# Two PSUM banks for the halves of a chunk's decays, two instead of three for the dense products

### What is the reference?

```python
seg = acs_t[..., :, None] - acs_t[..., None, :]
Lmat = jnp.where(mask, jnp.exp(jnp.where(mask, seg, 0.0)), 0.0)        # the decays
CB = jnp.einsum('bcqgn,bckgn->bcgqk', Cc, Bc)
y_diag = jnp.einsum('bcgqk,bcgrqk,bckgrp->bcqgrp', CB, Lmat, xdt)
states = jnp.einsum('bckgn,bckgr,bckgrp->bcgrpn', Bc, decay_out, xdt)  # the product of the new state
y_off = jnp.einsum('bcqgn,bcgrpn,bcqgr->bcqgrp', Cc, h_prev, jnp.exp(acs))
```

### What does the change do?

The decays get a second bank: the first half of a chunk's decays goes to bank 4, the second half to bank 2. While the sixteen slots are issued, the dense products take only the banks 0 and 1 in turn; in seams and merges they keep 0, 1 and 2. The bank of the new state (`SR`) is not touched: the bank that is shared is one of the dense ones. All other uses of `MMR` in `claim` become `dense()` in the same way as those shown.

```diff
-    MMR, TRR, ER, SR, YR, OR = (0, 1, 2), (3,), (4,), (5,), (6,), (7,)
+    MMR, TRR, ER, SR, YR, OR = (0, 1, 2), (3,), (4, 2), (5,), (6,), (7,)
+    in_slots = [False]
+
+    def dense():
+
+        return (0, 1) if in_slots[0] else MMR
...
     def pe_fm(e, key, sk, c0):
-        b, room = claim(MMR, *key)
+        b, room = claim(dense(), *key)
...
     def pe_cb(e, t, g):
         key = ("cb", t, g)
-        b, room = claim(MMR, *key)
+        b, room = claim(dense(), *key)
...
         for t in range(4):
             pe_seam(e, t)
+            in_slots[0] = True
             for g in range(4):
                 for j in range(4):
                     pe_slot(e, t, g, j)
+            in_slots[0] = False
             pe_merge(e, t)
```

More of the change, by code:

```diff
@@ L1644, in pe_proj @@
         ws = proj_slabs(t, half, b)
-        bk, room = claim(MMR, *key)
+        bk, room = claim(dense(), *key)
         e.wait_ge(*room)
```

### What does the profiler show before the change?

One profiled execution on the slowest core, in us unless ns is written; L12 is line 12 of the kernel. 1 busy time (PEld: TensorE's weight loads), 2 busy tenths in 40 slices (PEclk: granted clock), 3 DMA queues, 4 the chain that ended last, 5 costly groups with the idle time before them and its releaser, 6 DMA issues.

```text
span 1988.6 us, 32419 instructions; the slowest of 8 cores (1953.8 to 1988.6 us)
## 1 busy us (share of the span) xinstructions
PE 1492.9 (75%) x10050; PEld 785.9 (40%) x10050; DVE 1032.0 (52%) x1647; ACT 862.5 (43%) x1665; POOL 560.4 (28%) x752
## 2 busy tenths in 40 slices
PE   2569758658756778875868788896778788878886
PEld 1334434324323334443534344443444334435543
DVE  3627446335525677741224677752336677743443
ACT  2436536323313456653412565653334556644321
POOL 3313223131121223430111223443331223434411
PEclk9789889888878899997988899997898889998998
DMA  9477798794333735446797624448773644438855
GB/s 192 76 153 132 122 135 118 139 173 153 126 103 95 149 59 93 91 114 158 171 210 195 150 44 90 84 125 249 210 211 99 138 85 86 107 106 254 245 171 180
DMA packets 129670, 277.79 MB, mean 140 GB/s; under 512 B 14544, under 2 KB 87568, under 8 KB 110288
## 3 DMA queue, kind: packets, MB, share of 16 engines
q0 software_dynamic: 32320, 187.25, 45.5%
q1 hardware_dynamic: 97184, 88.47, 14.7%
HBM read 351.32 MB, written 55.02 MB: 204 GB/s over the span
## 4 chain that ended last, share of the span: by engine, by line
PE 42%; DMA 21%; DVE 13%; issue 11%; ACT 7%; POOL 3%; SPq 2%; DVEq 1%; ACTq 0%; POOLq 0%
PE psb L102 35%; DMA spx<-stg 6%; PE psb L101 4%; PE psb L105 3%; DVE cacc L130 3%; DMA slab<-cv 2%; DMA slab<-wcat 2%; SPq L152 2%; DVE t L120 1%; DMA s_h0n<-sts 1%; DMA slab<-ck 1%; DMA mv_p<-vf 1%; DMA ssm_s<-s_h0n 1%; DVE s_cacc L130 1%; ACT E L117 1%
## 5 line engine op out<-in xcount | busy, mean ns | idle before, releaser
L102 PE MATMUL psb<-hT,slab 128*128 128x512 bf16 x2560 | 608.7, 390 | 18.6 <-DVE CBm L120 12.6
L102 PEld LDWEIGHTS psb<-hT,slab 128*128 128x128 bf16 x2560 | 250.7, 100 | 316.2 <-issue 54.6
L130 DVE SCALAR_TENSOR_TENSOR cacc<-cext,cwT,cacc 128x512 f32<-128x512 f32 x288 | 231.0, 810 | 27.0 <-POOL cext L133 5.1
L120 POOL TENSOR_TENSOR xdd<-xdt,ecd 128x512 bf16<-128x512 bf16 x64 | 69.0, 1079 | 407.1 <-DVE xdt L120 298.3
L102 PE MATMUL psb<-slab,hT 128*128 128x512 bf16 x512 | 133.0, 411 | 39.8 <-DMA slab<-wcat 28.3
L130 DVE SCALAR_TENSOR_TENSOR MT<-E,CBm 128x512 bf16<-128x512 f32 x128 | 103.3, 818 | 109.1 <-ACT E L117 107.6
L117 ACT ACTIVATE gt<-psb 128x512 f32<-128x512 f32 x96 | 56.5, 597 | 202.4 <-PE psb L102 202.2
L102 PE MATMUL psb<-ysT,slab 128*128 128x512 bf16 x512 | 121.9, 397 | 7.3 <-DMA slab<-wb 7.3
L152 POOL DMA_DIRECT2D slab<-wb x70 | 39.5, 565 | 252.4 <-PE psb L102 187.5
L117 ACT ACTIVATE cacc<-psb,cbT,cwT 128x512 f32<-128x512 f32 x96 | 74.9, 780 | 74.9 <-PE psb L102 68.3
L102 PE MATMUL psb<-SelR,lhsE 108*128 108x512 bf16 x136 | 53.6, 394 | 67.2 <-ACT E L117 65.3
(11 more groups left out here) (318 smaller groups left out, 2834.9 us busy)
## 6 DMA issues: line engine op xcount, KB each, us to landing
slab<-wcat POOLq DMA_DIRECT2D x76, 1024.0 KB, 12.4
slab<-wb POOLq DMA_DIRECT2D x70, 1024.0 KB, 7.3
wb<-wcat POOLq DMA_DIRECT2D x16, 1024.0 KB, 14.3
s_h0n<-sts SPq DMA_DIRECT2D x64, 256.0 KB, 5.7
ssm_s<-s_h0n SPq DMA_DIRECT2D x64, 256.0 KB, 5.5
xt<-xp SPq DMA_DIRECT2D x22, 512.0 KB, 7.8
slab<-ck POOLq DMA_DIRECT2D x8, 1024.0 KB, 13.7
slab<-cv POOLq DMA_DIRECT2D x8, 1024.0 KB, 13.6
```

The source lines that it names most:

```text
L102: return self.e.matmul(out, lhsT=lhsT, rhs=rhs, start=start, stop=stop)
L120: return Dry() if self.e is None else self.e.tensor_tensor(out=out, in0=in0, in1=in1, op=op)
L130: return Dry() if self.e is None else self.e.scalar_tensor_tensor(out=out, in0=in0, scalar=scalar, in1=in1, op0=op0, op1=op1)
```

### What were the times without the change?

| | |
|---|---|
| median of three runs | 1992.64 us |
| profiled execution | 1990.35 us |
| span of its slowest core | 1988.6 us |
| spans of its eight cores | 1953.8 to 1988.6 us |
| TensorE busy | 1492.9 us, 75% |
| VectorE busy | 1032.0 us, 52% |
| ScalarE busy | 862.5 us, 43% |
| chain that ended last: TensorE / DMA / VectorE / ScalarE | 42% / 21% / 13% / 7% |
| granted TensorE clock, mean of the slowest core | 0.902 |

### What was expected?

The prediction took TensorE, ScalarE and VectorE to run in lockstep in the slots, each waiting on the others for banks. Terms of +30, +16 and -10 us gave +36 us on about 1988 us: 2024 us, between 1988 and 2062.

### Faster or slower?

New time over old: 1.0233, so slower.

The changed kernel takes 2035.05 us (median, 2028.15 to 2036.26). Against the kernel before it is slower by a ratio of 1.0233, with a 95% interval of 1.0195 to 1.0271: about 46 us. The profiled execution took 2036.26 us.

A forecast was written before the change was run, and what follows sets the result against it.

The forecast's parts named there:

- The CB bank: Slot with the CB product: second convolution product waits for its bank, VectorE stands still; three slots a block, +30 us.
- The taps' banks: Dense banks in the slots: TensorE's waits for convolution taps, 4.7 us a block, nearly double with one bank less, +16 us.
- The decay waits: TensorE's waits for the decays' exp: 2.5 of 13.3 us a block come back on the chain, mostly in the seam, -10 us.
- The other side: Decay waits hold the chain, 10 of 13.3 us a block return: about 1950 us; faster by over 2% had chance 0.05.

### Why was the prediction right, and which of its terms were off?

**The main cause.** The change made the kernel 2.3% slower (median 2035.05 us, ratio 1.0233) because the dense products lose one of three PSUM banks during the sixteen slots of a block. The narrowing alone, without the second decay bank, cost 2.8%. The second decay bank alone, with three dense banks kept, gained 0.6%. Together that makes the 2.3%: 56 us lost, 12 us gained, against 46 us measured.

**Direction and sum.** The prediction was 2024 us, between 1988 and 2062: a loss of 36 us net, made of +30 us for the bank that the CB product holds, +16 us for banks that the convolution taps hold, and -10 us for decay waits returned. The sum was near, and its parts were not.

**The CB bank: the route was right, the size too large.** The prediction said that with two dense banks the second convolution product after CB must wait until VectorE has masked CB, and that the decay half behind it then holds up VectorE. The chain of the changed kernel shows just that: CBm at 1168.95, the product at 1169.78, its taps on ScalarE until 1174.34, the exp of the decay half, and VectorE's `MT` at 1174.92, for which VectorE stood still for 4.43 us. From CBm to the next `xdt` VectorE took 10.8 us in this slot (1168.95 to 1179.79) and 7.4 us in the kernel before, 3.5 us more, where the prediction had said some 3. But with the CB product issued one place later, which took these waits from 31.9 to 3.0 us, the kernel was only about 15 us faster (2015.97 us, ratio 1.0155 against 1.0233), not 30. This is not quite the cost of the hold, since the move put a wait of 0.9 to 1.1 us for the first convolution's taps into the same slot, 11.6 us in all. All that the narrowing costs in the first two slots of a group is about 22 us by two other kernels: with two dense banks there alone and the second decay bank the ratio was 1.0053, with three everywhere and a second decay bank 0.9941. The two intervals leave some 12 us to either side, so that too large is likely and not proven. What the term left out is that a delay in the second slot need not last: when it was taken away, the long waits of the third slot grew from 36.3 to 46.1 us, so part of it was a wait that would have come anyway.

**The taps' banks: mis-sized the other way.** The prediction doubled the 4.7 us a block that TensorE waited for these banks and called that +16 us. With the third bank given back in the third and fourth slot of each group only, where no decays are made but convolutions, attention gates and z are, the kernel took 1993.28 us (ratio 1.0053): these two slots held about 36 us by the ratios (1.0233 against 1.0053), the greater part of the 56 us that the narrowing costs. This holds all dense products of the two slots, and the taps are the longest of their waits. Two things were left out, as the trace has them; neither was tested alone. First, three reads of ScalarE empty such a bank (780, 590 and 170 ns), and ahead of them in its order stand the state's cast, which waits 1.00 us for VectorE, and a table load of 1.28 us; with two banks such a delay reaches TensorE at the next product but one, where three let it run on for one more. The waits for the taps in the third block went from 4.7 to 10.8 us. Second, TensorE's clock falls behind some of these waits, which the sum had no term for.

**The clock.** Busy time and granted clock (the number ahead of the DMA share) of stretches of the changed kernel: the two dense products ahead of a 2.54 us wait, and the one behind it.

```profile
1300.40:1303.90 3.50, 3.50 (x19) 1.45 (x16) 3.33 (x6) 2.48 (x5) 0.83 (x1) 1.00 0.00 0
1306.50:1309.50 3.00, 2.95 (x8) 1.14 (x9) 2.79 (x4) 0.39 (x1) 0.67 (x1) 0.55 0.00 0
```

And the kernel before, behind a wait of 1.55 us for CBm:

```profile
1269.50:1271.40 1.90, 1.86 (x9) 0.90 (x10) 1.83 (x2) 0.00 (x0) 1.76 (x2) 1.00 0.98 129
```

A granted clock of 1.00 is the level of 2.4 GHz, and 0.55 is a stretch spent mostly at the other level, 1.2 GHz. The eight matmuls behind the 2.54 us wait took 3.36 us instead of 1.89, so that 1.5 us were lost on top of the wait. Not every such wait is followed by the lower level: of the twelve long waits for taps in the third slots of the changed kernel (2.54 to 5.00 us), eight are, and four, of 2.91 and 3.06 us, are not. How much of the 46 us is the clock's was not measured on its own. An estimate: in the slots of the last three blocks TensorE was busy for 529.4 us before and for 543.0 us after, as a mean over five cores that have the same matmuls to do, some 14 of the 41.5 us by which these slots grew. The Trainium skill, on the page "TensorE: Matmul & The Clock Gate", section "A second HAM failure mode: psum-queue depth-cycling", tells of a kernel that cycles through PSUM banks and loses throughput between bursts as the clock falls and recovers; the trace here agrees, with 1.00 ahead of the wait and 0.55 behind it.

**The decay waits: right, as far as the noise lets one see.** The prediction let about a fifth of these waits come back, 10 of some 53 us, because the chain runs over VectorE and ScalarE too. With three dense banks kept, a second decay bank was worth about 12 us (ratio 0.9941, interval 0.9886 to 0.9995, or 1 to 23 us), while TensorE's waits for the exp fell from 65.3 to 18.3 us. In the third block of the changed kernel the part from the first to the second CBm, where TensorE had waited 3.6 us for the exp, became 2.7 us shorter, near the 2.5 us a block of the forecast.

**The other side did not come.** The way to a faster kernel was that the decay waits hold the chain and most of them come back. With nothing taken from the dense products the gain was 0.6%, so that they hold little of it.

### What carries over to other kernels?

Before a PSUM bank is moved from one ring to another, ask of each ring not how long it waits now but how late its slowest reader can be. Here the ring with little waiting (4.7 us a block) lost far more by one bank fewer than the ring with much waiting (13.3 us a block) won by one more. A second decay bank gained 0.6% when it was shared with the product of the new state, and lost 2.3% when it was taken from the dense ring. A wait can also cost more than its length, where the clock falls behind it. And moving one wait away need not give its length back: the next one in TensorE's order may grow, as that for the taps did.

### What did the runs show of the hardware that was not expected?

The length of a wait alone did not tell whether the clock fell. In the kernel before, products behind a 1.55 us wait ran at a granted clock of 1.00; in the changed kernel, behind a 2.54 us wait, at 0.55, but behind a longer one of 2.91 us, fifty microseconds earlier, again at 1.00 (the row of the timeline, and the row of its stretch; the clock is the number ahead of the DMA share):

```profile
1253.37 1.89 PE L102 MATMUL psb<-hT,slab 128*128 128x512 bf16 x8 [2.91 <-ACT chist L117]
```

```profile
1253.30:1255.30 2.00, 1.93 (x9) 0.91 (x10) 1.90 (x3) 0.41 (x1) 0.68 (x1) 1.00 0.03 8
```

What sets the two apart, no run here shows. In the kernel with three dense banks in the third and fourth slot the second convolution product waits 3.99 us for CBm. The same two rows for it:

```profile
1263.70 3.57 PE L102 MATMUL psb<-hT,slab 128*128 128x512 bf16 x8 [3.99 <-DVE CBm L120]
```

```profile
1263.70:1266.70 3.00, 3.00 (x8) 1.08 (x9) 1.37 (x1) 0.00 (x0) 2.71 (x3) 0.50 0.93 164
```

At 0.50, the level of 1.2 GHz, its eight matmuls took 3.57 us where 1.89 us is usual. That kernel was still only 0.5% slower than the kernel before; how much of such a delay reaches the end was not measured.
